# Channel sums for the convolution norm on GpSimd, one product with ones for each instead of four, norm steps one level later

### What does this kernel compute?

```python
def _conformer_conv(cv, cg, dw_w, dw_b, ln_w, ln_b):
    u = cv * jax.nn.sigmoid(cg)
    ...
    uf = u.astype(jnp.float32)
    mu = jnp.mean(uf, axis=-1, keepdims=True)
    var = jnp.mean(jnp.square(uf - mu), axis=-1, keepdims=True)
    uf = (uf - mu) * lax.rsqrt(var + EPS) * ln_w + ln_b
    return jax.nn.silu(uf).astype(cv.dtype)
```

### Which lines change?

The four chunks of `acc` are added on GpSimd in two steps into `cv`, whose first content has been used by then, and TensorE does one product with ones on the sum. The squares are treated alike. TensorE does the mean after level 1's products instead of before the IV projection, and the variance after level 3's instead of level 2's. VectorE centres after level 1 instead of before level 0, and takes the reciprocal, the scaling by it, the affine step and the gate each one level later.

```diff
--- before.py
+++ after.py
@@ -240,9 +240,9 @@
              "params_in_psum", "params_ready", "projected", "evacuated_by_act", "evacuated_by_dve",
              "keys_ready", "forget_ready", "bound_steps", "bounds_ready", "totals_ready", "scaled_ready",
              "level_products", "levels_merged", "halves_ready")]
-        (cpart, cin_ok, u_ok, conv_ok, mu_ps, xc_ok, xc2_ok, var_ps, std_ok, ln_ok, lsg_ok, catb_ok) = [sem(n) for n in (
+        (cpart, cin_ok, u_ok, conv_ok, mu_ps, xc_ok, xc2_ok, var_ps, std_ok, ln_ok, lsg_ok, catb_ok, c_sum) = [sem(n) for n in (
             "conv_parts_projected", "conv_parts_evacuated", "conv_input_ready", "conv_ready", "conv_mean", "conv_centred", "conv_squares", "conv_var",
-            "conv_std", "conv_normed", "conv_sigmoid", "cat_conv_ready")]
+            "conv_std", "conv_normed", "conv_sigmoid", "cat_conv_ready", "conv_sums")]
         (av, o2_ok, oms_ps, ostd_ok, cata_ok, hprod, hpart, oconv, conv_added, rms2, n2_ok, hT_ps, hT_act,
          rw_ok, lgt_ps, lg_ok, ex4_ok, sel_ok, rank_ps, count_ps, gates_ok, gT_ps, gT_sb, routed) = [sem(n) for n in (
              "attended", "o_squares", "o_mean_square", "o_rms", "cat_heads_ready",
@@ -398,6 +398,14 @@
             g.tensor_copy(msk[:], msk_f).then_inc(msk_ok, 1)
 
             g.memset(am, 0.0).then_inc(fills, 1)
+            pool.wait_ge(conv_ok, TAPS * CH)
+            g.tensor_tensor(cv[:, 0:2, :], acc[:, 0:2, :], acc[:, 2:4, :], ALU.add).then_inc(c_sum, 1)
+            pool.wait_ge(c_sum, 1)
+            g.tensor_tensor(cv[:, 2, :], cv[:, 0, :], cv[:, 1, :], ALU.add).then_inc(c_sum, 1)
+            pool.wait_ge(xc2_ok, 1)
+            g.tensor_tensor(cv[:, 0:2, :], u[:, 0:2, 0:T], u[:, 2:4, 0:T], ALU.add).then_inc(c_sum, 1)
+            pool.wait_ge(c_sum, 3)
+            g.tensor_tensor(cv[:, 3, :], cv[:, 0, :], cv[:, 1, :], ALU.add).then_inc(c_sum, 1)
 
         @block.scalar
         def _(act):
@@ -743,25 +751,26 @@
             w.tensor_tensor(Q[0], q[:], FD[:, 0], ALU.mult)
             w.tensor_tensor(Q[1], q[:], FD[:, 1], ALU.mult).then_inc(w_ok, 1)
             dve.wait_ge(w_ok, 1)
-            dve.wait_ge(mu_ps, 1)
-            w.tensor_tensor(acc, acc, ps[:, 4:5, 0:T].to_broadcast([P, CH, T]), ALU.subtract).then_inc(xc_ok, 1)
             for k in range(N_GROW):
                 if k < BASE:
                     merge(k)
                 grow(k)
                 total(k)
-                if k == 2:
+                if k == 1:
+                    dve.wait_ge(mu_ps, 1)
+                    w.tensor_tensor(acc, acc, ps[:, 4:5, 0:T].to_broadcast([P, CH, T]), ALU.subtract).then_inc(xc_ok, 1)
+                if k == 3:
                     dve.wait_ge(std_ok, 1)
                     link(w.reciprocal(u[:, 1, 0:T], u[:, 0, 0:T]))
-                if k == 3:
+                if k == 4:
                     w.tensor_tensor(acc, acc, u[:, 1:2, 0:T].to_broadcast([P, CH, T]), ALU.mult).then_inc(ln_ok, 1)
-                if k == 4:
+                if k == 5:
                     dve.wait_ge(lsg_ok, 1)
                     for c in range(CH):
                         last = w.tensor_scalar(acc[:, c, :], acc[:, c, :], prmT[:, 20 + c:21 + c],
                                                prmT[:, 24 + c:25 + c], ALU.mult, ALU.add)
                     link(last)
-                if k == 5:
+                if k == 6:
                     w.tensor_tensor(cat[:, 4:8, :], acc, u[:, :, 0:T], ALU.mult).then_inc(catb_ok, 1)
             merge_base()
             dve.wait_ge(ev_act, GZ + 1)
@@ -1144,16 +1153,12 @@
 
             def mean():
 
-                pe.wait_ge(conv_ok, TAPS * CH)
-                for c in range(CH):
-                    last = mm(ps[:, 4, 0:T], ones_c[:], acc[:, c, :], start=(c == 0), stop=(c == CH - 1))
-                last.then_inc(mu_ps, 1)
+                pe.wait_ge(c_sum, 2)
+                mm(ps[:, 4, 0:T], ones_c[:], cv[:, 2, :], start=True, stop=True).then_inc(mu_ps, 1)
 
             def variance():
-                pe.wait_ge(xc2_ok, 1)
-                for c in range(CH):
-                    last = mm(ps[:, 4, T:2 * T], ones_c[:], u[:, c, 0:T], start=(c == 0), stop=(c == CH - 1))
-                last.then_inc(var_ps, 1)
+                pe.wait_ge(c_sum, 4)
+                mm(ps[:, 4, T:2 * T], ones_c[:], cv[:, 3, :], start=True, stop=True).then_inc(var_ps, 1)
 
             def project(i):
 
@@ -1195,17 +1200,17 @@
             project(FF)
             project(FB)
             project(QZ)
-            mean()
             begin(IV)
             project_part(IV, 0, 0, 2)
             products(0)
             project_part(IV, 0, 2, 4)
             products(1)
+            mean()
             project_part(IV, 0, 4, 8)
             products(2)
-            variance()
             project_part(IV, 1, 0, 4)
             products(3)
+            variance()
             project_part(IV, 1, 4, 8).then_inc(proj, 1)
             products(4)
             begin(GZ)
```

### Where does the old version spend its time?

One profiled execution on the slowest core, in us unless ns is written; L12 is line 12 of the kernel. 1 busy time (PEld: TensorE's weight loads), 2 busy tenths in 40 slices (PEclk: granted clock), 3 DMA queues, 4 the chain that ended last, 5 costly groups with the idle time before them and its releaser, 6 DMA issues.

```text
span 1114.4 us, 13148 instructions
## 1 busy us (share of the span) xinstructions
PE 1048.0 (94%) x5590; PEld 471.4 (42%) x5590; DVE 312.0 (28%) x722; ACT 137.0 (12%) x206; POOL 2.8 (0%) x12
## 2 busy tenths in 40 slices
PE   9999999999999999989899999999998989889887
PEld 8885754443434343434343333333343424333332
DVE  1987563132222212122121203031202121221223
ACT  3021302101010101010101010101010100101011
POOL 0000000000000000000000000000000000000000
PEclk9999999999999999989999999999999999999999
DMA  9943457989999999999999999999999999999993
GB/s 345 350 151 115 173 236 280 418 328 418 428 428 428 425 429 427 428 428 428 428 427 428 428 428 426 430 425 430 425 429 426 429 426 428 425 421 421 421 422 141
DMA packets 44780, 426.95 MB, mean 383 GB/s; under 512 B 5284, under 2 KB 5456, under 8 KB 15920
## 3 DMA queue, kind: packets, MB, share of 16 engines
q1 hardware_dynamic: 43104, 424.55, 91.2%
q10 hardware_dynamic: 1616, 1.52, 0.4%
HBM read 425.01 MB, written 1.05 MB: 382 GB/s over the span
## 4 chain that ended last, share of the span: by engine, by line
PE 67%; DMA 30%; issue 1%; DVE 1%; SPq 1%; ACT 0%; DVEq 0%
PE ps L1386 41%; DMA ring<-in_w 29%; PE ps L1328 5%; PE ps L1087 5%; PE ps L1433 4%; PE ps L1073 2%; DMA ring<-in_w_in 1%; PE ps L1187 1%; PE ps L1083 1%; PE ps L1171 1%; PE ps L1415 1%; PE ps L1405 1%; PE ps L1130 1%; PE ps L1356 1%; PE ps L1344 0%
## 5 line engine op out<-in xcount | busy, mean ns | idle before, releaser
L1386 PE MATMUL ps<-ring,xg 128*64 128x512 f32 x2112 | 483.6, 600 | 22.3 <-DMA ring<-in_w 11.9
L1386 PEld LDWEIGHTS ps<-ring,xg 128*64 128x64 f32 x2112 | 146.2, 137 | 295.8 <-issue 288.4
L1386 PE MATMUL ps<-ring,aT 128*64 128x512 f32 x960 | 228.8, 625 | 28.5 <-issue 27.1
L925 DVE TENSOR_TENSOR glu<-ps,b1T 128x256 f32<-128x256 f32 x64 | 24.2, 420 | 455.6 <-PE ps L1405 455.6
L1386 PEld LDWEIGHTS ps<-ring,aT 128*64 128x64 f32 x960 | 75.4, 143 | 158.2 <-issue 155.9
L964 DVE TENSOR_TENSOR h<-h,ps 128x512 f32<-128x512 f32 x64 | 44.0, 688 | 239.2 <-PE ps L1433 239.2
L1433 PE MATMUL ps<-y,gsel 128*128 128x512 f32 x128 | 70.7, 640 | 0.8 <-ACT y L589 0.8
L543 ACT ACTIVATE xg<-ps 128x512 f32<-128x512 f32 x30 | 17.9, 597 | 426.5 <-PE ps L1328 426.5
L1328 PEld LDWEIGHTS ps<-sel,n 128*128 128x128 f32 x480 | 55.8, 191 | 24.3 <-issue 24.3
L1328 PE MATMUL ps<-sel,n 128*128 128x128 f32 x480 | 61.6, 281 | 0.0
L1087 PE MATMUL ps<-nT,ring 128*128 128x256 f32 x256 | 56.7, 381 | 0.0
(11 more groups left out here) (200 smaller groups left out, 470.2 us busy)
## 6 DMA issues: line engine op xcount, KB each, us to landing
ring<-in_w SPq DMA_DIRECT2D x159, 2048.0 KB, 30.7
ring<-in_w SPq DMA_DIRECT2D x66, 1024.0 KB, 27.0
ring<-in_w_in SPq DMA_DIRECT2D x14, 1024.0 KB, 15.5
ring<-in_w_out SPq DMA_DIRECT2D x4, 1024.0 KB, 9.5
h<-in_x SPq DMA_DIRECT2D x2, 512.0 KB, 4.2
nrow<-in_norm_w ACTq DMA_DIRECT2D x1, 512.0 KB, 14.0
ring<-in_final_w SPq DMA_DIRECT2D x1, 512.0 KB, 24.8
out<-h SPq DMA_DIRECT2D x1, 512.0 KB, 2.8
```

The source lines that it names most:

```text
L925: last = w.tensor_tensor(dst[:, :, at], src[:, :, at], b1T[:, part, bass.ds(es[k], 1)].to_broadcast([P, 4, BLK]), ALU.add)
L1386: last = mm(ps[at, bank, :], x[:, chunk, at], ring[:, slot, part * CW:(part + 1) * CW], start=(chunk == 0), stop=(chunk == C - 1))
```

### How long did it take before?

| what | value |
|---|---|
| time, median of 3 | 1115.38 us (1115.16 to 1115.87) |
| profiled execution: its own time, its span | 1116.21 us, 1114.4 us |
| granted TensorE clock, mean | 0.985 |
| busy: PE, DVE, ACT, POOL | 94%, 28%, 12%, 0% |
| PE busy with the mean, with the variance | 82.43 to 84.32 us, 97.12 to 99.05 us |
| PE idle 78 to 129 us | 1.27 us inside level 1's products, 0.92 us ahead of level 6's |
| DVE: q ready | 84.97 us |
| DMA stream by 28 us slices from 251 us on | 328, 418, then about 428 GB/s to the end |
| queue's waits for slots, 100 to 300 us | 110 us for products of the expert stage, 83 us for those of the front |
| PE's waits for weights, from 130 us on | 13.3 us in 17 waits |

### Faster or slower?

The edit cost 0.58% of the run time.

The changed kernel takes 1121.38 us (median of 6, 1120.86 to 1124.28) against 1115.78 us for the kernel before in the same rounds: ratio 1.0058, 95% interval 1.0044 to 1.0071. It is slower by 5.6 us in the medians and by 6.5 us by the ratio, where 1.5 us was forecast. The profiled execution took 1121.31 us, its span is 1119.5 us, against 1114.4 us before.

A forecast was written before the change was run, and what follows sets the result against it. TensorE was taken to set the pace between 82 and 129 us. A 1.6 us loss less 0.6 gained makes 1.0 us later; with 0.5 for disturbance, 1.5 us in all: 1116.9 us, range 1114.6 to 1119.0.

The forecast's parts named there:

- 1.5 us was forecast: Whole kernel: 1.0 us later on TensorE plus 0.5 us for VectorE and GpSimd disturbing each other.
- 0.5 for disturbance: VectorE and GpSimd disturb each other as the additions meet level 2's scalings: 0.5 us added.
- A shift there should reach the end nearly whole: TensorE between 82 and 129 us: its delay or gain reaches the end, as the later weight stream's start alone can move.
- TensorE gains 0.6 us: Up to the end of level 2's products: 1.73 saved, less 0.7 waiting for q and 0.43 for one product.
- something that might vanish: The 1.3 us pause inside level 1's products gone, with additions near one pass: the faster way, 1114.4 us.
- The forecast's 0.43 us for one product: Cost on TensorE of the mean's one product, subtracted in the gain up to the end of level 2's products.
- Waits some 3 us ahead of the variance: TensorE waits some 3 us for the variance's input, whose chain with the product is 8.3 us long.
- 1.9 with hand-overs: GpSimd's two dependent additions ahead of the variance: 1.6 us estimated, plus 0.3 for two hand-overs.
- The strong form: GpSimd's additions held until level 2's two scalings, 2.4 us, are over: loss 3.4 us, time 1118.8 us.
- Later moves fall into VectorE's idle time: Norm steps moved later, behind the variance, fall where VectorE is idle; no time is added for them.

### Why was the prediction wrong?

The main cause of the 5.6 us is TensorE's wait ahead of the variance, which comes from where the new order puts the norm's steps, and the half clock behind it. VectorE now centres only after level 1, so the chain to the variance (scalings, totals, centring, ScalarE's square, two GpSimd additions, 9.0 us from 99.05 to 108.05 us) is still running when TensorE arrives at 104.0 us. TensorE waits 4.10 us and then works at half clock. With the variance one piece of projection later and all else as changed, the kernel took 1116.64 us, ratio 1.0007 (0.9995 to 1.0020), instead of 1121.38. With the sums alone and the old order it took 1114.79 us, ratio 0.9995; with the new order alone and no sums on GpSimd, 1119.09 us, ratio 1.0034 (1.0024 to 1.0044), mostly for the mean's four products, which lie there behind a pause in level 1's products and cost 2.9 us.

At the end of the projection behind the variance TensorE is 6.4 us later than before: 1.8 us from the stretch up to level 2's products, less 1.7 for the variance's four products that no longer stand ahead of level 3's, and then 4.1 for the wait, 1.1 for the variance's one product and 1.1 for the projection behind it, which the half clock lengthens.

TensorE's lead or lag against the kernel before, step by step:

| at the end of | forecast, us late | measured, us late |
|---|---|---|
| level 1's products | -1.0 | +0.3 |
| the mean's product | -0.6 | +1.5 |
| level 2's products | -0.6 | +1.8 |
| level 3's products and the variance | +1.0 | +5.3 |
| the projection behind them | +1.0 | +6.4 |
| start of the expert stage | +1.0 (+1.5 with 0.5 for disturbance) | +6.25 |

- **"A shift there should reach the end nearly whole": right in the main.** 6.25 us at the start of the expert stage, 5.1 us in the spans of the profiled executions, 5.6 us in the medians. With the old mean's four products added, 6.2 us there came out as 4.6 us.
- **"TensorE gains 0.6 us" up to the end of level 2's products: wrong, it lost 1.8 us.** The forecast moved everything behind the mean 1.0 us ahead. But a pause inside level 1's products ends at a time that TensorE does not set: 91.39 us before, 91.48 after. Work removed ahead of it only makes the pause longer, 2.29 instead of 1.27 us. The prediction named this pause only as something that might vanish, and its sum let it move along as a fixed delay. With the old mean's 1.7 us put back as work whose result nothing reads, the pause ended at 91.54 us and level 2's products ended 1.24 us earlier than in the changed kernel. The mean had been free where it was. The forecast's 0.43 us for one product was small as well: at full clock it adds 0.6 us. That the pause waits for a fetch of instructions is argued, not shown; that its end does not follow TensorE's work is shown.
- **The half clock was left out of the sum: the largest omission, some 3 us.** The granted clock falls to 0.50 behind both pauses (91.4 to 94.4 and 109.2 to 111.6 us were read at 0.50 throughout); in the kernel before it was 1.00 from 82 to 129 us. Behind the first it cost 1.3 us: from the pause's end to the end of level 2's products TensorE took 7.53 us, and 6.23 us in the kernel with the old mean's products added, where the clock stayed at 1.00 and eight more of level 1's products lay in the stretch. Behind the second it cost 1.7 us: with four products whose result nothing reads in the wait, the clock stayed at 1.00, and the projection behind the variance ended 1.3 us earlier than in the changed kernel although the variance had started 0.4 us later.
- **"Waits some 3 us ahead of the variance": the right mechanism, too small.** It was 4.10 us. (The 3 us follow from a chain of 7.8 us up to the product and level 3's products 4.8 us behind level 2's; the 6.7 us of the forecast hold the variance's old four products as well.) The steps on VectorE and ScalarE came as forecast, 5.8 us against 5.9; the additions took 3.2 us instead of 1.9 with hand-overs. Undisturbed they take 1.26 and 0.72 us, 2.0 us in all, where the forecast had 1.6; in the wait they met VectorE's scalings and took 1.52 and 1.59 us. For such disturbance 0.5 us was set aside: it was 1.1 us, over twice as much. The strong form, that the additions are held until both scalings are over, at 2.4 us more, did not occur. The Trainium skill, "SBUF — State Buffer", section "SBUF: two separate sides", says that VectorE's instructions with two inputs from SBUF and GpSimd's take a shared pair of ports in turn, each for the whole instruction. By that, the second addition would be held by a scaling or hold one, and the trace agrees: 1.59 against 0.72 us on one side, 2.28 against 1.22 us on the other.
- **"Later moves fall into VectorE's idle time": right.** From the end of the projection, +6.4 us, to the expert stage, +6.25 us, nothing is added.

The range, up to 1119.0 us, was too narrow because these errors all go the same way and do not come singly: a longer pause and a longer wait each bring down the clock behind them.

### What carries over to other kernels?

Before work is taken off an engine, look at what ends its next pause. If the pause ends at a time that the engine's own work does not set, work ahead of it that fits into it is free and its removal gains nothing, and a longer pause can lower TensorE's clock for what follows. When a reduction is split over several engines, place its consumer by the length of the whole chain of hand-overs, not by the length of the product, and put a piece of independent work in front that is longer than the chain's rest. Price a long wait of TensorE with the half clock that can follow it: here 4.1 us of wait cost 5.8.

### What did the runs show of the hardware?

- A pause of 2.3 to 2.5 us inside level 1's products was followed by a granted clock of 0.50 in all five kernels that had it, one of 1.3 to 1.4 us in the two others by 1.00. The wait of 4.10 us was followed by 0.50 in both kernels that had it, a pause of 1.80 us in level 5's products by 1.00.
- The same sixteen matmul instructions at the start of the expert stage, behind the same wait of 0.7 us, took 2.05 us at a granted clock of 1.00 in five of the seven kernels, and 3.61 and 3.65 us at 0.52 in the two with the sums alone and with the wait filled. The pause just ahead does not settle the clock alone.
- An instruction fetch of 16 KB shows right behind the end of the weights' transfers, and a stop of TensorE by 1.3 to 2.5 us, at one place of its instruction stream, ends 2.2 to 2.4 us behind it in all seven kernels. A second such place, in level 5's products, cost nothing visible before and in the changed kernel, 0.45 us with the sums alone and 1.80 us with the variance moved later.
- Two GpSimd additions of 512 and 256 float32 elements on 128 partitions take 1.26 and 0.72 us alone, and 1.52 and 1.59 us beside VectorE's additions and multiplications of SBUF operands.
